# Late work in rows, halo result first, rotation in halves and a prepared tail in an eight-core diffusion block

### What does this kernel compute?

```python
for i in range(DEPTH):                       # DEPTH = 2, D_MODEL = 1024, SEQ = 1024, CTX_LEN = 256
    sh1, sc1, g1, sh2, sc2, g2 = split(silu(c) @ ada_w[i] + ada_b[i], 6)
    h = modulate(rmsnorm(x, norm_mix[i]), sh1, sc1)
    if i == 0:                               # 8 heads, 128 + 64 (rotary) wide, keys: context and latent
        h_c = modulate(rmsnorm(ctx, norm_mix[i]), mc[0], mc[1])
        y = mla_mixer(h, h_c, ...)           # softmax(q k^T * scale) v, then @ w_o
    else:
        b_g, c_g, xv = split(h @ w_in, 3)
        y = (b_g * conv3(c_g * xv)) @ w_out
    x = x + g1 * y
    hf = modulate(rmsnorm(x, norm_ffn[i]), sh2, sc2)
    x = x + g2 * ((silu(hf @ w_gate) * (hf @ w_up)) @ w_down)
return rmsnorm(x, final_norm)
```

### What was edited?

- Late rows of mods are counted singly (`ada_rows`). Seven are done ahead of the first head's exponentials, in places named `LATE_GAPS`, and 4 or 5 instead of 4 in a tile; none between the output projection's residuals. GpSimd's queue starts on them after the last keys instead of after `uv_w`.
- The first transpositions go over six PSUM banks instead of four and run a unit ahead; the second spreading of c comes after the fourth unit. Three products on zeros open TensorE's program.
- Rotary queries are made twice, in the lower and upper 64 partitions; the rotation is done in two halves of four heads. Two of the three rotary score products then use 64 rows each, one in either half of the array.
- The halo tile comes first, its keys split over four strips of 32 columns, and its result is joined by two products. The copy of transposed probabilities is ScalarE's alone.
- Six of the eight head products come ahead of the last head's values, and the first three groups of the output projection run over seven heads, with the last head's steps between them.
- ScalarE's tables are loaded ahead by dummy activations; the last residual also scales by the norm's weight, and the final product is two operations instead of eight.
- Weight slots are 8 and 3 instead of 7 and 4, and some are filled earlier.

```diff
-SLOTS_X, SLOTS_K = 7, 4
+SLOTS_X, SLOTS_K = 8, 3
...
-LATE_QUERY, LATE_EXP, LATE_TILE = 1, 1, (2, 2, 2, 2, 2, 2, 2, 2, 0)
-LATE_WO, LATE_HID0, LATE_DOWN0 = (2, 5), (1, 4, 6, 9, 11, 13, 15, 17, 19), (0, 2, 4)
-LATE_CONV, LATE_HID1 = (1, 3, 5, 7), (1, 4, 7, 10)
+LATE_GAPS, LATE_TILE = (2, 2, 2, 1), (4, 5, 4, 5, 4, 5, 4, 2)
+LATE_HID0, LATE_DOWN0 = (4, 6, 8, 11, 13, 15, 18, 20), (0, 2, 4)
+LATE_CONV, LATE_HID1 = (0, 2, 4, 6, 7), (1, 4, 7, 10)
...
-TILES = HEADS + 1
+TILES = HEADS
+EDGE_TILES = ((0, 3), (3, 6), (6, 8), (8, 10))
...
-        for u, chunks in enumerate((2, 3, 5)):
+        w_in(0)
+        for u, chunks in ((1, 2), (2, 3), (3, 5)):
...
+        sp.wait_ge(pt_mm, 3 * TILES)
+        w_in(SLOTS_X)
+        sp.wait_ge(pv_mm, TILES - 1)
+        w_in(SLOTS_X + 1)
         sp.wait_ge(pv_mm, TILES)
-        for u in range(SLOTS_X, UNITS):
+        for u in range(SLOTS_X + 2, UNITS):
...
+    def turn_bank(u, b):
+        return (4 * u + b) % 6 + 2 * ((4 * u + b) % 6 > 3)
...
+        def rope_pair(n):
+            pe.wait_ge(*((kv_a, LT - 1 + n) if n < 2 else (kv_d, n - 1)))
+            for head in range(2):
+                feature = (2 * n + head) * ROPE
+                for k in range(QT):
+                    for at in (0, ROPE):
+                        last = mm(ps[at:at + ROPE, q_bank(Q_ROPE + n), head * STRIP:(head + 1) * STRIP],
+                                  uqr_w[:, k, feature:feature + ROPE], cqn[:, k, :], start=k == 0, stop=k == QT - 1,
+                                  tile_position=(0, at))
+            last.then_inc(q_mm, 1)
...
+        for _ in range(3):
+            mm(ps[:, 0, 0:2 * P], sh32[:, 0:4, :].rearrange("p k n -> p (k n)"), sh32[:].rearrange("p k n -> p (k n)"),
+               start=True, stop=True)
         pe.wait_ge(in_cond, 16)
         pe.wait_ge(in_const, 16)
         nc.tensor.transpose(ps[:, 5, 0:2 * KD], c_row[0:2 * KD, :], const[0:2 * KD, 0, 0:2 * KD]).then_inc(cond_mm, 1)
         pe.wait_ge(cond_set, 1)
         spread(0)
         turned_unit(0)
-        spread(1)
-        pe.wait_ge(cs_a, 1)
+        turned_unit(1)
         rows(0)
-        turned_unit(1)
+        turned_unit(2)
         columns(0)
         rows(1)
-        turned_unit(2)
+        turned_unit(3)
         columns(1)
         rows(2)
-        turned_unit(3)
+        pe.wait_ge(turn_a, 6)
+        pe.wait_ge(turn_d, 6)
+        spread(1)
         columns(2)
         rows(3)
         columns(3)
...
+        def ends_scores():
+            pe.wait_ge(q_set, Q_ABS + HEADS)
+            pe.wait_ge(key_a, 3)
+            pe.wait_ge(key_d, 2)
+            pe.wait_ge(ends_q, 2)
+            for part in range(2):
+                for j, (first, end) in enumerate(EDGE_TILES):
+                    last = mm(ps[32 * j:32 * j + 32, 6, 0:(end - first) * P], q_ends[:, part, :],
+                              keys_t[:, part, first * P:end * P], start=part == 0, stop=part == 1,
+                              tile_position=(0, 32 * j))
+            last.then_inc(ends_mm, 1)
+        def ends_tops():
+            pe.wait_ge(ends_top, 1)
+            mm(ps[:, 6, 3 * P:4 * P], top_ends.broadcast_to([P, P]), ident, start=True, stop=True).then_inc(ends_row, 1)
+        def ends_turned():
+            pe.wait_ge(ends_exp, 2)
+            for t in range(3):
+                rows = P if t < 2 else 64
+                last = nc.tensor.transpose(ps[:, 7, t * P:t * P + rows], probs_ends[0:rows, t * P:(t + 1) * P],
+                                           const[0:rows, 0, 0:rows])
+            last.then_inc(ends_pt, 1)
+        def ends_values():
+            pe.wait_ge(ends_pts, 1)
+            for t in range(3):
+                for j, (first, end) in enumerate(EDGE_TILES):
+                    if first + t < end:
+                        last = mm(ps[32 * j:32 * j + 32, 6, 0:KVL], pt_ends[:, t * P + 32 * j:t * P + 32 * j + 32],
+                                  kvt[:, first + t, 0:KVL], start=t == 0, stop=first + t == end - 1,
+                                  tile_position=(0, 32 * j))
+            last.then_inc(ends_v, 1)
+        def ends_joined():
+            pe.wait_ge(ends_o, 1)
+            mm(ps[:, 6, P:P + 32], ot_ends, sel32, start=True, stop=True)
+            mm(ps[:, 6, P + 32:P + 64], rsum_ends.broadcast_to([P, P]), sel32, start=True, stop=True)\
+                .then_inc(ends_sum, 1)
...
-                for part, w in enumerate((nope, rope)):
-                    last = mm(ps[0:rows, s_bank(i) + c, 0:size], w, chunk_ap(keys_t[:, part, :], c), start=part == 0,
-                              stop=part == 1)
+                    pe.wait_ge(pt_a, 3 * (i - 1))
+                mm(ps[:, s_bank(i) + c, 0:size], qa[:, i, MINE], chunk_ap(keys_t[:, 0, :], c), start=True, stop=False)
+            if i == 0:
+                ends_tops()
+            if i == 2:
+                ends_joined()
+            for c, at in ((0, 0), (1, ROPE), (2, 0)):
+                size = CHUNKS[c][1]
+                last = mm(ps[:, s_bank(i) + c, 0:size], qz[at:at + ROPE, i, MINE],
+                          chunk_ap(keys_t[at:at + ROPE, 1, :], c), start=False, stop=True, tile_position=(at, 0))
             last.then_inc(s_mm, 1)
...
+        def head_out(n):
+            if n == 0:
+                pe.wait_ge(in_uv, 16)
+                pe.wait_ge(ends_set, 1)
+                pe.wait_ge(ol_set, HEADS - 2)
+            elif n >= HEADS - 2:
+                pe.wait_ge(ol_set, n + 1)
+            if n >= HEADS - 2:
+                pe.wait_ge(pt_a, 3 * TILES)
+            elif n >= 3:
+                pe.wait_ge(ot_d if n % 2 == 0 else ot_a, (n - 3) // 2 + 1)
+            mm(ps[:, o_bank(n), 0:STRIP], uv_w[:, n, :], o_lat[:, n, :], start=True, stop=True).then_inc(ot_mm, 1)
+        ends_scores()
         scores(0)
         for i in range(TILES):
             if i + 1 < TILES:
                 scores(i + 1)
-            if i == HEADS:
+            else:
+                values_turned(TILES - 3)
+            if i == 0:
+                ends_turned()
+            turned(i)
+            if i == 0:
+                ends_values()
+            else:
                 values(i - 1)
-            turned(i)
-            if 0 < i < HEADS:
-                values(i - 1)
-        values_turned(TILES - 3)
-        pe.wait_ge(ol_set, TILES - 2)
+        for n in range(HEADS - 2):
+            head_out(n)
+        values_turned(TILES - 2)
         values(TILES - 1)
-        values_turned(TILES - 2)
-        values_turned(TILES - 1)
-        for n in range(HEADS):
-            if n == 0:
-                pe.wait_ge(in_uv, 16)
-                pe.wait_ge(ol_set, TILES)
-            elif n >= BANKS:
-                pe.wait_ge(ot_set, n - BANKS + 1)
-            mm(ps[:, n % BANKS, 0:STRIP], uv_w[:, n, :], o_lat[:, n, :], start=True, stop=True).then_inc(ot_mm, 1)
+        head_out(HEADS - 2)
...
-        pe.wait_ge(ot_set, HEADS)
-        for m in range(KD):
+        def wo_block(m, n):
+            b = m * HEADS + n
+            if b % UNIT == 0:
+                pe.wait_ge(in_w[b // UNIT], 16)
+            return mm(ps[:, m, 0:STRIP], slots[b // UNIT][:, b % UNIT, :], o_t[:, n, :], start=n == 0, stop=n == HEADS - 1)
+        pe.wait_ge(ot_a, 3)
+        pe.wait_ge(ot_d, 3)
+        for m in range(3):
+            for n in range(HEADS - 1):
+                if m == 0 and n == HEADS - 2:
+                    pe.wait_ge(ot_a, 4)
+                wo_block(m, n)
+            if m == 0:
+                values_turned(TILES - 1)
+            elif m == 1:
+                head_out(HEADS - 1)
+        pe.wait_ge(ot_d, 4)
+        for m in range(3):
+            last = wo_block(m, HEADS - 1)
+            last.then_inc(g_mm, 1)
+        at[0], at[1] = 3 * HEADS, 3
+        for m in range(3, KD):
             group([(o_t[:, n, :], None) for n in range(HEADS)], STRIP)
...
+        for n in range(0, HEADS - 2, 2):
+            head_out(n)
+        values_back(TILES - 2)
         values(TILES - 1)
-        values_back(TILES - 2)
+        head_out(HEADS - 2)
         values_back(TILES - 1)
-        for n in range(HEADS):
-            act.wait_ge(ot_mm, n + 1)
-            nc.scalar.copy(o_t[:, n, :], ps[:, n % BANKS, 0:STRIP]).then_inc(ot_set, 1)
+        table_of(3, ACT.Sqrt)
...
             deviation(norm, D)
+            table_of(4 if norm == N_FFN0 else 5, ACT.Silu)
             for f in range(FT):
                 act.wait_ge(raw_set, raw_first + f + 1)
                 if f >= 2:
                     act.wait_ge(hid_set, hid_first + f - 1)
                 nc.scalar.activation(gate_s[:, f % 2, 0:cols], gate_r[:, f % 2, first:first + cols], ACT.Silu,
                                      bias=gate_r[:, f % 2, past:past + 1]).then_inc(gate_set, 1)
+            table_of(6 if norm == N_FFN0 else 7, ACT.Sqrt)
...
+        def ada_rows(count):
             for _ in range(count):
-                u = late[0]
+                u, half = divmod(late[0], 2)
```

(128 more changed lines are left out.)

190 lines of the change are left out of this document (105 added, 85 removed).

### What did one profiled run look like?

How to read it: one execution, slowest core, us unless ns; L and a number is a source line. 1 busy time by engine, 2 the same in 40 slices (tenths; PEclk the granted TensorE clock), 3 DMA queues, 4 the chain that set the end, 5 groups by cost and what they waited for, 6 DMA issues and landing times.

```text
span 545.4 us, 10073 instructions; the slowest of 8 cores (536.0 to 545.4 us)
## 1 busy us (share of the span) xinstructions
PE 514.6 (94%) x3724; PEld 482.3 (88%) x3724; DVE 260.1 (48%) x611; ACT 108.1 (20%) x251; POOL 26.7 (5%) x49
## 2 busy tenths in 40 slices
PE   6779899989988999999999999999999999999993
PEld 6669787657756999999999999999999999999993
DVE  3377776888981734444533221755534333221112
ACT  3343446334342131000010001000112100000001
POOL 0110100111110000000000000000000000000000
PEclk9979999999996888888888888888888888889997
DMA  7999999999999999999999999999998777640001
GB/s 226 334 341 338 339 341 327 331 337 274 261 263 287 333 331 342 339 332 341 330 333 343 340 342 326 342 336 344 341 339 271 249 233 267 243 165 1 2 1 38
DMA packets 19136, 152.80 MB, mean 280 GB/s; under 512 B 2048, under 2 KB 3472, under 8 KB 4112
## 3 DMA queue, kind: packets, MB, share of 16 engines
q1 hardware_dynamic: 13328, 110.21, 60.6%
q0 software_dynamic: 5760, 41.95, 23.7%
HBM read 151.62 MB, written 0.52 MB: 279 GB/s over the span
## 4 chain that ended last, share of the span: by engine, by line
PE 78%; DVE 10%; issue 6%; DMA 4%; ACT 1%; DVEq 0%; ACTq 0%; SPq 0%; POOLq 0%
PE ps L669 66%; DVE ada_ring L951 4%; DMA ada_ring<-ada 4%; PE ps L460 3%; DVE top L1126 2%; PE ps L403 2%; PE ps L472 2%; PE ps L614 1%; PE ps L591 1%; PE ps L415 1%; DVE spare L1004 1%; PE ps L645 1%; DVE rstd L1018 1%; PE ps L497 0%; PE ps L559 0%
## 5 line engine op out<-in xcount | busy, mean ns | idle before, releaser
L669 PE MATMUL ps<-h,wx 128*128 128x131 f32 (+2 forms) x1068 | 144.6, 308 | 0.0
L669 PEld LDWEIGHTS ps<-h,wx 128*128 128x128 f32 x1068 | 143.9, 223 | 0.0
L669 PE MATMUL ps<-h,wk 128*128 128x129 f32 (+2 forms) x724 | 96.6, 305 | 0.0
L669 PEld LDWEIGHTS ps<-h,wk 128*128 128x128 f32 x724 | 96.2, 221 | 0.0
L951 DVE SCALAR_TENSOR_TENSOR ada_ring<-ada_ring,cs 128x1024 f32<-128x1024 f32 x80 | 94.1, 1221 | 0.4 <-DMA ada_ring<-ada 0.4
L669 PE MATMUL ps<-hid,wx 128*128 128x128 f32 (+1 forms) x652 | 81.3, 293 | 0.0
L669 PEld LDWEIGHTS ps<-hid,wx 128*128 128x128 f32 x652 | 81.1, 209 | 0.0
L907 ACT ACTIVATE gate_s<-gate_r 128x130 f32<-128x130 f32 (+1 forms) x44 | 17.8, 404 | 151.0 <-DVE gate_r L1178 150.9
L1159 DVE SCALAR_TENSOR_TENSOR x<-ps,mods,x 128x130 f32<-128x130 f32 (+1 forms) x32 | 11.2, 351 | 72.6 <-PE ps L669 71.7
L1183 DVE TENSOR_TENSOR up_r<-ps,rstd 128x131 f32<-128x131 f32 (+1 forms) x44 | 12.9, 293 | 62.5 <-PE ps L669 62.5
L1267 POOL DMA_DIRECT2D ada_ring<-ada x40 | 21.3, 532 | 335.9 <-DVE ada_ring L951 303.9
(11 more groups left out here) (149 smaller groups left out, 415.8 us busy)
## 6 DMA issues: line engine op xcount, KB each, us to landing
wx<-stream SPq DMA_DIRECT2D x42, 1408.0 KB, 18.1
ada_ring<-ada POOLq DMA_DIRECT2D x40, 1024.0 KB, 12.6
wk<-stream SPq DMA_DIRECT2D x20, 1408.0 KB, 16.4
ada_ring<-ada SPq DMA_DIRECT2D x8, 1024.0 KB, 16.8
xt<-x_all SPq DMA_DIRECT2D x5, 1024.0 KB, 20.1
uq_w<-attn_w SPq DMA_DIRECT2D x1, 2048.0 KB, 31.6
dq_w<-attn_w SPq DMA_DIRECT2D x1, 1024.0 KB, 23.4
dkv<-w_dkv SPq DMA_DIRECT2D x1, 768.0 KB, 11.7
```

The costliest lines, as they stand in the source:

```text
L669: last = mm(ps[:, g % BANKS, 0:cols], weight(), a, start=k == 0, stop=k == len(parts) - 1)
```

### How fast was the old version?

| | us |
|---|---|
| median of three runs | 546.72 |
| the runs | 544.24, 546.72, 561.21 |
| the profiled execution, its own time | 546.95 |
| its span on the slowest core | 545.4 |
| spans of cores 0 to 7 | 539.6, 538.5, 536.8, 536.0, 543.0, 545.4, 540.1, 541.5 |
| TensorE busy | 514.6 (94% of the span) |
| VectorE busy | 260.1 (48%) |
| ScalarE busy | 108.1 (20%) |

### What was predicted before the run?

TensorE was taken to bound the tiles and to stream weights without a gap from 175.08 us. Gains of 11.5, 4.5, 1.5 and 2.3 us, about 20 us, less 1 us for late rows, gave 528 us, range 519 to 539 us.

### Did it help?

New time over old: 0.9935, so faster.

| | before | after |
|---|---|---|
| median of six runs, us | 545.59 | 541.48 |
| ratio, with its 95% interval | | 0.9935 (0.9914 to 0.9957) |
| profiled execution, us, and its slowest core's span | 546.95, 545.4 | 541.03, 539.5 |
| mean span of the eight cores | 540.1 | 535.9 |

A forecast was written before the change was run, and what follows sets the result against it.

The forecast's parts named there:

- end of attention: Last head's values to output projection: 14.5 us leave, the halo at the front gives back some 3 us; net 11.5 us.
- the halo's new cost: Halo tile moved to the front, packed into four column strips: gives back some 3 us of the 14.5 us.
- tiles: Attention tiles, TensorE taken as the limit, 8.11 us apart: 0.65 us less over seven tiles, 4.5 us.
- 1 us for late rows: Rows of mods moved by the change that arrive late: 1 us taken off the sum of about 20 us.
- front: Second spreading leaves the first unit's path, warm transpositions gain; doubled rotary queries and rotation give most back: 1.5 us gained.
- tail: End of the kernel: table load of 1.28 us and about 1 us of final products go, 2.3 us gained.
- the strongest way to no gain: Gaps and tiles: rows late on saturated DMA, VectorE waits about 2 us in each of eight tiles; time near 546 us.
- The 14.5 us: End of attention: 13.6 us there and halo's scores, about 4.3 us, leave; six head products, about 2.8 us, come in.

### Why was the prediction wrong?

The forecast was 528 us, 19 us less; measured were 541.48 us, 4 us less (ratio 0.9935, 0.9914 to 0.9957). The direction was right and the size was not: the end of attention gained nearly what was forecast, and two other terms had the wrong sign.

| us gained | forecast | measured, mean of the cores |
|---|---|---|
| end of attention, less the halo's new cost | 11.5 | 10.0 |
| tiles, less 1 us for late rows | 3.5 | -1.9 |
| front, up to the first per-head scores | 1.5 | -5.1 |
| tail (measured on the two slowest cores) | 2.3 | 1.4 |

The halo's products at their new place take 3.6 us of TensorE, 1.5 us ahead of the scores and 2.1 us in the first tiles; the table books them with the end of attention, as the forecast did.

**The main cause** that the runs show is late rows: VectorE makes rows of mods from loads that bring two rows in 1 MB, and these came too late. In attention it waited for them 8.4 us in the mean of the cores, 1.1 us before the change. The change does 4.5 such rows in a tile instead of 4, and weight units fill the slots beside them until about 129 us; DMA was full (332 to 344 GB/s from 96 to 136 us on the slowest core). A 1 MB load of rows then took 15.0 us to land, and tiles took 8.7 to 11.4 us on the slowest core. With four weight units held back until the sixth head's values, and nothing else changed, loads landed in 6.9 us, the wait was 1.3 us, and the ratio fell from 0.9935 to 0.9786. With eight rows moved from the first four tiles to the first FFN, and the weights as they were, the wait was 0.5 us and the ratio 0.9754 (some 1.1 us of this because one more tile became shorter, in which VectorE also waits for the halo's result). Either side of DMA's budget gave back 1.5 to 1.8 points, 8 to 10 us of the 15 us that were missing; in the profiled executions the output projection began 5.8 and 7.4 us earlier.

**The step that failed first** is the one on the tiles. The forecast took TensorE for their limit, counted 0.65 us less in each of seven, and set 1 us for rows that arrive late. From the first per-head scores to the eighth head's end it took 61.4 us in the mean instead of 57.4 us: a loss of 4.0 us, of which 2.1 us are the halo's products.
- The term for late rows was mis-sized. With the weights held back the same stretch took 54.9 us, so rows that came late cost some 6.5 us there, not 1 us. The forecast had named this as the strongest way to no gain, with the 2.3 MB per tile and the filling slots, and had then given it next to nothing in the sum. The trace before already showed DMA at a share of 0.90 to 1.01 in every stretch of the tiles on the slowest core.
- TensorE was not the limit of the 8.11 us between two tiles. VectorE was: the 8.11 us were read from its maxima, which came that far apart on all eight cores at the end, and they are filled by four rows of mods, the maxima, a copy of 0.69 us and a wait of 0.96 us for the exponentials. TensorE by itself took 7.73 us a tile before the change, on a core where it was behind and had no gap, and takes 7.69 us after it. The three rotary products did shrink, from 2.16 to 1.48 us, but the three products ahead of them grew from 2.14 to 2.68 us; why is not shown. So the 0.42 us that a tile gained where rows were in time came from VectorE, which lost the copy and whose waits for exponentials fell from 7.7 us to 0.4 us, as it does rows there now. No run undid these one by one. With the weights held back the stretch was 2.5 us shorter than before the change, or 4.6 us without the halo's products. That this is close to the 4.5 us that were counted is luck, as TensorE's own saving is 0.04 us a tile.

The Trainium skill, in "DMA: Bandwidth & Descriptors", section "Queues, rings and completion order", says that each DMA engine takes turns, packet by packet, between the queues that have work. The traces are in line with it: rows from GpSimd's queue landed in 15.0 us beside weights from SyncE's, and in 6.9 us with those held back; the turns themselves no run shows.

**The front** was forecast to gain 1.5 us and lost 6.6 us up to the first per-head scores, 1.5 us of it the halo's scores. This is as large a miss as the tiles, and only part of it is shown.
- 2.3 us were lost by 31 us, when the scaled key weights are done. The prediction took the second spreading of c (2.42 us) off the first unit's path and counted that as a gain. But the later units come when DMA brings them, so little was to be won there, and transposing a unit ahead put the wait for the third unit, 3.22 us on one core, ahead of the second's row products. With the spreading early again the scaled key weights came 0.9 us earlier, which is hardly more than runs with this part unchanged differ (32.9 to 33.5 us); with the units also in turn they came at 31.3 us, as before the change. Neither moved the ratio: at the normed queries no more than 0.4 us of it was left.
- Between the normed queries and the scores it took 16.8 us instead of 12.7 us. Two rows of mods stand there on VectorE, at 1.22 us each, ahead of the rotation; without them it took 1.1 us less. The halo's scores are 1.48 us. The doubled rotation is the likely rest, some 1.5 us: on the slowest cores VectorE was at it from 84.83 to 91.05 us after the change, from 83.54 to 87.41 us before. It was not undone in a run, so that share is argued, not shown.

**The end of attention** came out nearly as forecast. The 14.5 us set for what leaves there are not the sum of the terms named for it (13.6 + 4.3 - 2.8 = 15.1 us). From the eighth head's scores to the output projection it took 12.1 us instead of 25.8 us in the mean, 13.6 us less; the halo's 3.6 us compare with 3 us that were set.

**The tail** gave 1.4 us of the 2.3 us. The table load of 1.28 us is gone. But the product that takes up the sum of squares began 1.2 us after the last weight product instead of 0.8 us, since the residual now also scales ahead of that sum, and from the first of the last products to the first store it took 0.8 us instead of 1.2 us, 0.4 us less where about 1 us was set.

With the weights held back, the two rows moved and the spreading early, the ratio was 0.9743, some 531.6 us of 545.6 us. The first scores then still came at 93.6 us, 4.7 us later than before the change, so the forecast's 528 us would have needed the front as well.

### What carries over to other kernels?

Before work that feeds on DMA is put into another engine's gaps, add up what all queues ask for in that stretch and set it against the rate that the trace shows: 4.5 rows of 0.52 MB in 7.69 us are some 307 GB/s of some 340, and leave next to nothing for a prefetch beside them. A prefetch that is not needed yet (here weights that come after four units of 22 blocks, at 0.26 us a block, so 23 us into the stream) is better held back than let in beside loads that an engine waits for. And a step that stands on the chain of waits is no gain when moved, if the step behind it would have waited for DMA in its place. Which engine sets the pace of a loop is read from who waits for whom: TensorE showed 7.88 us busy of 8.00 us here, and VectorE set the 8.11 us.

### What did the runs show of the hardware?

On the slowest core, 1 MB loads on GpSimd's queue issued between 90 and 130 us took 12.6 to 16.3 us to land in the changed kernel, and 5.3 to 9.5 us with four weight units on SyncE's queue held back.

On the slowest core before the change, TensorE ran at a granted clock of 0.61 from 168 to 176 us, in the mean between its levels of 1.2 and 2.4 GHz, after waits of up to 2.4 us in the halo tile; on the seven others it was 0.97 to 1.00. Its output projection began at 175.1 us, theirs at 170.3 to 172.7 us, and from the eighth head's scores to there it took 28.2 us, against 25.8 us in the mean of the cores. So some 2.4 us of what the forecast took from that core for the end of attention were one core's in one execution.
